# A decoder layer on one core: the stretch between the mixing product and the experts is put in a new order

## The chip, the cores and the metric

One Trainium2 chip, one of its cores. The metric is the time of one execution of the whole program in device microseconds (us); less is better. Of the kernel before there are three timed executions and one profiled execution, of which all rows come. An execution's time is a little longer than its span, which runs from the first to the last instruction.

## What is computed

One decoder layer for 320 tokens (256 of a prompt, 64 of eight samples), width 1024, in fp32:

```
u = x @ w_in
mix = concat(A, B, C) @ w_out      # conv module, sparse attention, retention
h = LN(alpha*x + mix)
y = LN(alpha*h + MoE(h) + (p @ w_ple) * sigmoid(h @ w_plg))

logits = h @ w_router + b_router   # 32 experts
top_v, top_e = top_k(logits, 4); gate = softmax(top_v)
hu = h @ w_up[e] + b_up[e]         # 2048 columns, g even, u odd
act = (clip(u) + 1) * g * sigmoid(1.702 g)
MoE = sum over the 4 of gate * (act @ w_down[e] + b_down[e])
```

`p` has 256 columns. A token's place within its expert (its rank) is the number of earlier tokens that chose the same expert.

## The kernel before, in words

The five engines have each its own written order of work (one block per engine in `build`), held together by semaphores. A PSUM job is one bank's worth of TensorE output. `jobs()` (L111) lists all jobs in order; a job's bank is its place in the list modulo 8, `open_bank` waits until the job eight places before was emptied, `full` and `freed` wait for a job to be computed or emptied. So the list must follow TensorE's order, and a late emptying holds the eighth job behind it. Tokens are handled in three tiles `m` of 128, 128 and 64; products with 1024 columns are two jobs `c` of 512 columns.

Around the change the order is:

- TensorE ends the retention products (L779 to L792), waits for the normalised conv and retention rows, turns them (jobs `mx`, L793), then the mix `wo` for the three tiles (L807), the turns of h (`hT`, L815), the router (L825), the gate and embedding products of tile 0 (`plg`, `ple`, L836, L845; 8 and 2 products for each `c`), ranks and count for all tiles (L846 to L858), gate and embedding of tiles 1 and 2, the turn of the gate matrix G (`GT`), and the six down-bias products (`bd`, L868), each an fp32 product of 32 rows. Then the stream begins with the turn of the first expert's rows (`turn_x`, L876, into banks 6 and 7).
- VectorE adds x to the mix and makes h by a layer norm (L1547), copies hT out of PSUM (L1560), clears small buffers (L1567), chooses the experts tile by tile (L1572), does the first gated embedding (L1585), makes the slot numbers for all tiles at once (L1602 to L1616), then count, G, the other gated embeddings, and adds the bias products (L1643).
- ScalarE takes the square roots of the norms (L979), the exponentials of the chosen logits, and the sigmoids of the gates (L1101). Each change of function loads a table.
- POOL waits for `flat_ready` (L1835), writes the 320 x 4 entries into a slot table in DRAM by twelve indirect DMAs (L1840), loads the table (L1843) and gathers the rows of h for the first expert (L1850).
- SP's queue loads weights and small tensors in program order (L441 to L478). Chunk 4 of expert 0 lies over `ln`, chunk 5 over hT, so the latter waits for the last gate job (L477).

The stream (32 experts, or more rounds if one has over 128 tokens) takes each expert's weights in 12 chunks of 1 MB. Six chunk buffers are in flight: SP loads chunk s + 6 when VectorE has made the low half of chunk s (`next_weights`, L480). ScalarE copies a chunk to `w_hi` in a rounded fp32 form that TensorE takes at its fast rate (L1114, in the loop L1152), VectorE makes the rest `w_lo = w - w_hi` (L1660), and TensorE sums high x high, (for experts with over 64 tokens) low x high, and high x low (L905). The rows are split in the same way into `x_hi` (L1120) and `x_lo` (L1665). `w_plg`, `w_ple` and the late constants lie in the same memory as `w_hi`, `w_lo` and `x_split` (L174 to L222):

```
w_plg = Cut(0, 4 * SLOT, early_part).take(KT, D)
w_ple = Cut(4 * SLOT, 5 * SLOT, early_part).take(2, D)
```

That is why ScalarE waits for `chunk_used` to be raised by VectorE (L1655) behind its last bias addition, before it writes the first `w_hi`. At the start of the stream VectorE makes three low halves, then the low half of the rows (L1759), on which TensorE's first product waits.

## Time and profile before

| | us |
|---|---|
| median of the three timed executions | 1750.04 (1747.75 to 1750.27) |
| profiled execution | 1752.75 |
| its span | 1751.1 |
| TensorE busy | 1496.4 (85%) |
| VectorE busy | 1288.8 (74%) |
| ScalarE busy | 1000.4 (57%) |
| POOL busy | 304.8 (17%) |
| granted TensorE clock, mean | 0.897 of full speed |

PE is TensorE, PEld its weight loads, DVE VectorE, ACT ScalarE; L533 is the helper `mm`, L536 the helper `turn`, L1208 and L987 the helper `take`. An fp32 product or turn may stand as two records (48 products as x96); a turn as one. In a timeline a line gives start, length, engine, line, operation and shapes, and in brackets how long the engine was idle before it and what ended that. In windows a line gives the stretch, its length, the busy us of PE, PEld, DVE, ACT and POOL, then the granted clock (1.00 is 2.4 GHz, 0.50 is 1.2 GHz), the DMA engines' share and GB/s. In the chain of waits a line gives start, length and what held the program there.

### The profile page before, as it was taken

The page shows a single profiled execution, that of the slowest core. Times are in us where ns is not written, and L with a number is a line of the kernel's source. Part 1 is how long each engine was busy: PE and PEld are TensorE (multiplying, and loading weights), DVE is VectorE, ACT ScalarE, POOL GpSimd, SP SyncE. Part 2 cuts the span into 40 slices and gives each one's busy share as a digit, 9 for nine tenths or more (in the row PEclk, how much of TensorE's full clock was granted, in tenths as well). Part 3 has the DMA queues.
Part 4 walks back from the last instruction along what each step waited for, and adds up shares of the span by engine and source line. Part 5 has one row for each costly group of instructions (what it writes and reads, how often), then busy time and mean ns, then how long its engine had stood idle before and what let it go on. Part 6 is the DMA issues. An engine that isn't in the chain of part 4 may idle for free.

```text
span 1751.1 us, 22646 instructions
## 1 busy us (share of the span) xinstructions
PE 1496.4 (85%) x6955; PEld 1155.0 (66%) x6956; DVE 1288.8 (74%) x1315; ACT 1000.4 (57%) x865; POOL 304.8 (17%) x416
## 2 busy tenths in 40 slices
PE   5982878859987899999999999999999999999850
PEld 3761667633536677777877777777887778778740
DVE  0337553763426899999889999999977997898836
ACT  0011332510105788888668878878756886787620
POOL 5304888600120000100100010000000001000000
PEclk8996775759887999999999999999988999999975
DMA  9985352321317899999979999999967999799732
GB/s 353 350 244 145 91 215 97 88 91 51 136 49 268 335 380 387 388 386 388 357 286 387 385 391 379 388 385 390 386 243 285 382 391 360 272 397 385 268 140 82
DMA packets 123834, 498.26 MB, mean 285 GB/s; under 512 B 20945, under 2 KB 46114, under 8 KB 89522
## 3 DMA queue, kind: packets, MB, share of 16 engines
q1 hardware_dynamic: 103026, 454.30, 68.5%
q0 software_dynamic: 14768, 29.16, 4.9%
q10 hardware_dynamic: 5984, 14.11, 2.3%
q8 instruction: 28, 0.46, 0.1%
q14 instruction: 28, 0.23, 0.0%
HBM read 499.17 MB, written 26.25 MB: 300 GB/s over the span
## 4 chain that ended last, share of the span: by engine, by line
PE 54%; DVE 17%; issue 12%; ACT 7%; SPq 5%; DMA 3%; DVEq 1%; ACTq 0%; POOL 0%; POOLq 0%
PE psum L533 51%; DVE w_lo L1660 8%; ACT w_hi L1152 5%; SPq L390 4%; PE psum L536 3%; DMA arena<-in_w_up 1%; DMA early<-in_pages 1%; DVE arena L1716 1%; DVE arena L1785 1%; DVE arena L1335 1%; DVE arena L1208 1%; DVE arena L1336 1%; DVE arena L1237 1%; SPq L387 0%; ACT arena L1029 0%
## 5 line engine op out<-in xcount | busy, mean ns | idle before, releaser
L1660 DVE TENSOR_TENSOR w_lo<-arena,w_hi 128x2048 fp32r<-128x2048 f32 x384 | 860.7, 2285 | 63.6 <-ACT w_hi L1152 51.1
L1152 ACT ACTIVATE w_hi<-arena 128x2048 fp32r<-128x2048 f32 x376 | 715.2, 1917 | 237.3 <-PE psum L533 236.9
L533 PE MATMUL psum<-w_hi,x_split 128*128 128x512 f32 x2208 | 581.9, 398 | 18.0 <-DVE x_split L1672 9.5
L533 PEld LDWEIGHTS psum<-w_hi,x_split 128*128 128x128 f32 x2208 | 417.5, 191 | 105.4 <-issue 18.7
L533 PE MATMUL psum<-w_lo,x_split 128*128 128x512 f32 x1536 | 433.8, 405 | 49.0 <-DVE w_lo L1660 44.2
L533 PE MATMUL psum<-arena 128*128 128x64 f32 (+11 forms) x2270 | 424.4, 365 | 52.2 <-DMA arena<-in_w_in 18.7
L533 PEld LDWEIGHTS psum<-arena 128*128 128x128 f32 (+5 forms) x2270 | 334.3, 217 | 144.2 <-issue 82.5
L533 PEld LDWEIGHTS psum<-w_lo,x_split 128*128 128x128 f32 x1536 | 282.8, 191 | 154.8 <-DVE w_lo L1660 100.8
L1856 POOL DMA_INDIRECT y_dram<-y_part,arena x32 | 49.6, 1551 | 1046.4 <-ACT y_part L1135 954.7
L536 PE MATMUL psum<-arena 128*128 128x128 f32 (+4 forms) x501 | 81.9, 318 | 77.3 <-ACT arena L1035 30.3
L536 PEld LDWEIGHTS psum<-arena 128*128 128x128 f32 (+4 forms) x501 | 67.1, 160 | 93.9 <-issue 60.6
L1237 DVE TENSOR_REDUCE arena<-early 128x32 f32<-128x2048 f32 x16 | 35.8, 2281 | 107.1 <-DMA early<-in_pages 107.1
L1812 POOL TENSOR_SCALAR arena<-arena,conv_w 128x256 f32<-128x256 f32 (+1 forms) x120 | 84.3, 703 | 11.8
L1813 POOL TENSOR_TENSOR arena<-arena 128x256 f32<-128x256 f32 (+1 forms) x120 | 67.4, 561 | 10.0
L1130 ACT ACTIVATE arena<-psum 128x512 f32<-128x512 f32 x128 | 65.4, 597 | 4.5 <-PE psum L533 3.9
L1003 ACT ACTIVATE arena<-psum 128x320 f32<-128x320 f32 x23 | 10.1, 437 | 91.7 <-PE psum L533 91.4
L533 PE MATMUL psum<-early,arena 128*128 128x512 f32 (+1 forms) x152 | 61.9, 611 | 0.0
L1208 DVE COPY arena<-psum 128x128 f32<-128x128 f32 (+5 forms) x69 | 30.3, 450 | 36.2 <-PE psum L536 23.1
L1850 POOL DMA_INDIRECT arena<-h_dram,arena x32 | 39.6, 1239 | 67.7 <-PE psum L536 54.1
L982 ACT ACTIVATE arena<-arena 128x1 f32<-128x1 f32 (+1 forms) x6 | 1.2, 203 | 82.2 <-DVE arena L1217 82.2
L533 PEld LDWEIGHTS psum<-early,arena 128*128 128x128 f32 (+1 forms) x152 | 24.2, 171 | 34.4 <-issue 34.3
L1672 DVE TENSOR_TENSOR x_split<-psum,x_split 128x512 fp32r<-128x512 f32 x27 | 18.7, 691 | 36.9 <-ACT x_split L1122 36.9
(204 smaller groups left out, 758.0 us busy)
## 6 DMA issues: line engine op xcount, KB each, us to landing
arena<-in_w_up SPq DMA_DIRECT2D x256, 1024.0 KB, 7.5
arena<-in_w_down SPq DMA_DIRECT2D x128, 1024.0 KB, 6.9
early<-in_pages SPq DMA_DIRECT2D x160, 128.0 KB, 2.8
arena<-in_w_in ACTq DMA_DIRECT2D x23, 512.0 KB, 7.3
arena<-in_pages POOLq DMA_DIRECT2D x32, 128.0 KB, 7.6
early<-in_pages POOLq DMA_DIRECT2D x32, 128.0 KB, 6.5
arena<-in_pages SPq DMA_DIRECT2D x32, 128.0 KB, 2.2
early<-in_w_plg SPq DMA_DIRECT2D x1, 4096.0 KB, 14.3
```

What stands on the lines that cost most here:

```text
L390: eng.dma_start(dst[:, bass.ds(k * 1024 + n * 256, 256)], A["pages"][bass.ds(page, 1), :, part * 256:part * 256 + 256].rearrange("a p n -> ...
L533: return TE.matmul(out, lhsT, rhs, start=start, stop=stop, skip_group_check=True)
L536: return TE.transpose(out, in_, ident[0:in_.shape[0], 0:in_.shape[0]])
L1130: SE.activation(hu[0:CAP, n * 512:n * 512 + 512], psum[0:CAP, n, :], ACT.Copy).then_inc(hu_ready, 1)
L1152: SE.activation(w_hi[:, (8 + t) % 3], chunk_in[(8 + t) % 6], ACT.Copy).then_inc(hi_ready, 1)
L1208: last = VE.tensor_copy(dst, src)
L1237: last = VE.tensor_reduce(cm[:, b, kind].rearrange("p (a b) -> p a b", b=2), cmp_slot[:, b % 2, :, kind].rearrange("p a (b s) -> p a b s", ...
L1660: VE.tensor_tensor(w_lo[:, at], chunk_in[buf], w_hi[:, at].bitcast(f32), SUB).then_inc(lo_ready, 1)
L1812: seen(GE.tensor_scalar(tmp, src(t), conv_w[:, k, t:t + 1], None, MUL))
L1813: seen(GE.tensor_tensor(dst, dst, tmp, ADD))
L1850: pool.indirect_dma_start(out=xg, out_offset=None, in_=h_dram, in_offset=bass.IndirectOffsetOnAxis(ap=slots[:, i, 0:1].bitcast(u32), axis= ...
L1856: pool.indirect_dma_start(out=y_dram, out_offset=bass.IndirectOffsetOnAxis(ap=slots[:, i, 1:2].bitcast(u32), axis=0), in_=y_rows, in_offse ...
```

## The change

Bank list and order are rewritten; buffers move so that the embedding's input can be loaded before the mix.

- The embedding product (`ple`) goes ahead of the turns of the mix, on all three tiles; ScalarE copies it to SBUF. pT is loaded as soon as the prompt attention has ended.
- Turns of h, router, choice, ranks and slot numbers are done per tile, between the mix products of the other tiles as far as they come; ScalarE instead of VectorE copies hT.
- POOL starts writing slots after the first tile's numbers.
- The gate products follow ranks and count. The third tile's goes behind the turn of the first expert's rows, and the split of these rows ahead of the stream.
- G and the down bias are laid out three times on 96 rows (high, low, high against high, high, low) in the rounded form, so each bias product is one fast pass.
- The clearing memsets move ahead of the layer norms.

The diff, cut (indentation taken off; the moves of buffers and the new semaphores left out):

```diff
...
-out += [("ri", 0), ("ri", 1), ("rS_s", 0), ("rS_s", 1)] + [("mx", m) for m in range(3)]
-out += [("wo", m, c) for m in range(3) for c in range(2)]
-out += [("hT", m, c) for m in range(3) for c in range(2)]
-out += [("router", m) for m in range(3)]
-out += [(w, 0, c) for c in range(2) for w in ("plg", "ple")]
-out += [("rank", m) for m in range(3)] + [("count",)]
-out += [(w, m, c) for m in range(1, 3) for c in range(2) for w in ("plg", "ple")]
-out += [("GT",)] + [("bd", m, c) for m in range(3) for c in range(2)]
+out += [("ri", 0), ("ri", 1), ("rS_s", 0), ("rS_s", 1)]
+out += [("ple", m, c) for m in range(3) for c in range(2)] + [("mx", m) for m in range(3)]
+out += [("wo", 0, 0), ("wo", 0, 1), ("wo", 1, 0), ("wo", 1, 1), ("hT", 0, 0), ("hT", 0, 1), ("wo", 2, 0), ("wo", 2, 1)]
+out += [("hT", 1, 0), ("hT", 1, 1), ("router", 0), ("router", 1), ("hT", 2, 0), ("hT", 2, 1), ("rank", 0), ("router", 2)]
+out += [("rank", 1), ("rank", 2), ("count",), ("plg", 0, 0), ("plg", 0, 1), ("GT",), ("plg", 1, 0), ("plg", 1, 1)]
+out += [("bd", m, c) for m in range(3) for c in range(2)] + [("plg", 2, 0), ("plg", 2, 1)]
...
 y_rows = y_part[:, 0:D]
...
 y_tok = [arena[:, 0:2 * SLOT], arena[:, 2 * SLOT:4 * SLOT]]
...
+full(sp, ("po", 1, 3))
+sp.dma_start(pT, A["pT"]).then_inc(pT_in, 16)
...
-sp.dma_start(bdn[0:NE, :], A["b_down"]).then_inc(moe_in, 16)
...
+    sp.dma_start(bdn[n * NE:(n + 1) * NE, :], A["b_down"]).then_inc(moe_in, 16)
 sp.dma_start(entries, A["entries"]).then_inc(entries_in, 16)
...
 weights(0, 4)
-full(sp, ("ple", 2, 1))
...
     close(last, job)
+pe.wait_ge(ple_in, 16)
+pe.wait_ge(pT_in, 16)
+for m in range(3):
+    for c in range(2):
+        job = ("ple", m, c)
+        open_bank(pe, job)
+        for k in range(2):
+            last = mm(ps(job)[0:MT[m], :], pT[:, k, tok(m)], w_ple[:, k, c * 512:c * 512 + 512], k == 0, k == 1)
...
     job = ("rank", m)
     open_bank(pe, job)
+    pe.wait_ge(mask_ready, m + 1)
     for j in range(m + 1):
         w = const("lower") if j == m else ones
         last = mm(ps(job)[0:MT[m], 0:NE], w[0:MT[j], 0:MT[m]], Mk[0:MT[j], j], j == 0, j == m)
     close(last, job)
...
+def embedding_gate(m):
+    for c in range(2):
+        job = ("plg", m, c)
+        open_bank(pe, job)
+        for k in range(KT):
+            last = mm(ps(job)[0:MT[m], :], hT[:, k, tok(m)], w_plg[:, k, c * 512:c * 512 + 512], k == 0, k == KT - 1)
+        close(last, job)
+mixed_out(0)
+mixed_out(1)
+turn_h(0)
+mixed_out(2)
+turn_h(1)
+pe.wait_ge(moe_in, 16 * 6)
+router(0)
+router(1)
+turn_h(2)
+ranks(0)
+router(2)
+ranks(1)
+ranks(2)
 job = ("count",)
 open_bank(pe, job)
 for j in range(3):
     last = mm(ps(job)[:, 0:NE], ones[0:MT[j], :], Mk[0:MT[j], j], j == 0, j == 2)
 close(last, job)
-gated_embedding(1)
-gated_embedding(2)
+pe.wait_ge(plg_in, 16)
+embedding_gate(0)
 job = ("GT",)
 open_bank(pe, job)
 pe.wait_ge(G_ready, 1)
 for m in range(3):
-    last = turn(ps(job)[0:NE, tok(m)], G[0:MT[m], m])
+    last = turn(ps(job)[0:3 * NE, tok(m)], G[0:MT[m], m].rearrange("p a b -> p (a b)"))
 close(last, job)
-freed(pe, ("GT",))
+embedding_gate(1)
+pe.wait_ge(gates_ready, 1)
+pe.wait_ge(bias_ready, 1)
 for m in range(3):
     for c in range(2):
         job = ("bd", m, c)
         open_bank(pe, job)
-        close(mm(ps(job)[0:MT[m], :], GTs[0:NE, tok(m)], bdn[0:NE, c * 512:c * 512 + 512], True, True), job)
-for job in list(JOB)[-8:]:
-    freed(pe, job)
+        close(mm(ps(job)[0:MT[m], :], gate_parts[:, tok(m)], bias_parts[:, c * 512:c * 512 + 512], True, True), job)
...
+last_on = {bank(job): job for job in JOB}
+gates_left = [("plg", 2, c) for c in range(2)]
+for k in (6, 7):
+    assert last_on[k] not in gates_left
+    freed(pe, last_on[k])
+turn_x(0)
+embedding_gate(2)
+for k in range(6):
+    freed(pe, last_on[k])
 pe.wait_ge(items_ready, 1)
 n_items = pe.value_load(items_i[0:1, 0:1], min_val=NE, max_val=NI)
 stream(0)
...
+act.wait_ge(rows_out, 16 * 13)
+for m in range(3):
+    for c in range(2):
+        job = ("ple", m, c)
+        take(job, (ple[m][0:MT[m], c * 512:c * 512 + 512], ps(job)[0:MT[m]]))
...
+root(6, rstd2)
+take_h(0)
+root(7, rstd2)
+take_h(1)
+root(8, rstd2[0:MT[2]])
+take_h(2)
+act.wait_ge(moe_in, 16 * 6)
+act.wait_ge(states_out, 32)
+SE.activation(bias_parts, bdn[0:3 * NE], ACT.Copy).then_inc(bias_hi, 1)
...
-            freed(act, ("ple", m, 0) if c else ("ple", m - 1, 1))
+            act.wait_ge(sig_e, 2 * m + c)
...
+squash_gate(0)
+squash_gate(1)
+act.wait_ge(rows_out, 16 * 13)
+rows_copy(0)
+squash_gate(2)
...
-    rows_copy(i0)
+    if r:
+        rows_copy(i0)
...
+dve.wait_ge(conv_out, 48)
+for t in (idxf, g4, rank, onehot, weighted):
+    last = VE.memset(t, 0.0)
+seen(last)
+VE.memset(xg, 0.0).then_inc(xg_clear, 1)
+seen(VE.memset(gsum, 1.0))
...
-dve.wait_ge(h_ready, 3)
-full(dve, ("wo", 2, 1))
-for m in range(3):
-    for c in range(2):
-        job = ("hT", m, c)
-        M = MT[m]
-        take(job, (hT[:, 4 * c:4 * c + 4, m * 128:m * 128 + M], ps(job).rearrange("p (k n) -> p k n", k=4)[:, :, 0:M]))
-dve.wait_ge(moe_in, 16 * 5)
...
+dve.wait_ge(moe_in, 16 * 6)
...
+round_step = float(NE - CAP * NI)
+def place(m):
+    M, job = MT[m], ("rank", m)
+    full(dve, job)
+    VE.tensor_tensor(weighted[0:M, m], onehot[0:M, m], ps(job)[0:M, 0:NE].unsqueeze(1).to_broadcast([M, TOPK, NE]), MUL)\
+        .then_inc(bank_free[bank(job)], 1)
+    freed(dve, job)
+    at = rank[0:M, m]
+    seen(VE.tensor_reduce(at, weighted[0:M, m], AX, ADD))
+    VE.tensor_scalar(past1[0:M, m], at, CAP - 0.5, round_step, ALU.is_gt, MUL)
+    VE.tensor_scalar(past2[0:M, m], at, 2 * CAP - 0.5, round_step, ALU.is_gt, MUL)
+    seen(VE.scalar_tensor_tensor(out=flat[0:M, m], in0=at, scalar=float(NI), in1=idxf[0:M, m], op0=MUL, op1=ADD))
+    seen(VE.tensor_tensor(flat[0:M, m], flat[0:M, m], past1[0:M, m], ADD))
+    seen(VE.tensor_tensor(flat[0:M, m], flat[0:M, m], past2[0:M, m], ADD))
+    VE.tensor_copy(flat_i[0:M, m], flat[0:M, m]).then_inc(flat_ready, 1)
+choose(0)
+choose(1)
+place(0)
+choose(2)
+place(1)
+place(2)
...
-        s = sg[0:M, 0:512]
-        job = ("ple", m, c)
-        full(dve, job)
-        VE.tensor_tensor(acc[0:M, m, cols], s, ps(job)[0:M], MUL).then_inc(bank_free[bank(job)], 1)
-        freed(dve, job)
+        freed(dve, ("ple", m, c))
+        VE.tensor_tensor(acc[0:M, m, cols], sg[0:M, 0:512], ple[m][0:M, cols], MUL).then_inc(sig_e, 1)
+        dve.wait_ge(sig_e, 2 * m + c + 1)
         seen(VE.scalar_tensor_tensor(out=acc[0:M, m, cols], in0=h[0:M, m, cols], scalar=ALPHA,
                                      in1=acc[0:M, m, cols], op0=MUL, op1=ADD))
...
+def last_gated_embedding():
+    M, m = MT[2], 2
+    for c in range(2):
+        cols = slice(c * 512, c * 512 + 512)
+        freed(dve, ("plg", m, c))
+        VE.tensor_tensor(ple[m][0:M, cols], sg[0:M, 0:512], ple[m][0:M, cols], MUL).then_inc(sig_e, 1)
+        dve.wait_ge(sig_e, 2 * m + c + 1)
+        VE.tensor_tensor(acc[0:M, m, cols], acc[0:M, m, cols], ple[m][0:M, cols], ADD)
...
-gated_embedding(0)
-for m in range(3):
-    M, job = MT[m], ("rank", m)
-    full(dve, job)
-    VE.tensor_tensor(weighted[0:M, m], onehot[0:M, m], ps(job)[0:M, 0:NE].unsqueeze(1).to_broadcast([M, TOPK, NE]), MUL)\
-        .then_inc(bank_free[bank(job)], 1)
-for m in range(3):
-    freed(dve, ("rank", m))
-seen(VE.tensor_reduce(rank.rearrange("p m k -> p (m k)"), by_choice(weighted), AX, ADD))
-round_step = float(NE - CAP * NI)
-VE.tensor_scalar(past1, rank, CAP - 0.5, round_step, ALU.is_gt, MUL)
-VE.tensor_scalar(past2, rank, 2 * CAP - 0.5, round_step, ALU.is_gt, MUL)
-seen(VE.scalar_tensor_tensor(out=flat, in0=rank, scalar=float(NI), in1=idxf, op0=MUL, op1=ADD))
-seen(VE.tensor_tensor(flat, flat, past1, ADD))
-seen(VE.tensor_tensor(flat, flat, past2, ADD))
-VE.tensor_copy(flat_i[:, :, :], flat).then_inc(flat_ready, 1)
...
-VE.tensor_reduce(G, weighted.rearrange("p m k e -> p m e k"), AX, ADD).then_inc(G_ready, 1)
-VE.memset(xg, 0.0).then_inc(xg_clear, 1)
+seen(VE.tensor_reduce(G[:, :, 0], weighted.rearrange("p m k e -> p m e k"), AX, ADD))
+VE.tensor_copy(G[:, :, 1:3], G[:, :, 0:1].to_broadcast([128, 3, 2, NE])).then_inc(G_ready, 1)
+dve.wait_ge(bias_hi, 1)
+third = slice(2 * NE, 3 * NE)
+VE.tensor_tensor(bias_parts[third], bdn[third], bias_parts[third].bitcast(f32), SUB).then_inc(bias_ready, 1)
+gated_embedding(0)
+full(dve, ("GT",))
+gates = ps(("GT",))[:, 0:NT]
+VE.tensor_copy(gate_parts, gates[0:3 * NE]).then_inc(gates_hi, 1)
+dve.wait_ge(gates_hi, 1)
+second = slice(NE, 2 * NE)
+VE.tensor_tensor(gate_parts[second], gates[second], gate_parts[second].bitcast(f32), SUB).then_inc(gates_ready, 1)
+dve.wait_ge(gates_ready, 1)
+VE.memset(r1[:, 6:7], 0.0).then_inc(bank_free[bank(("GT",))], 1)
 gated_embedding(1)
-gated_embedding(2)
-take(("GT",), (GTs[0:NE], ps(("GT",))[0:NE, 0:NT]))
...
-        VE.tensor_tensor(a, a, ps(job)[0:M], ADD).then_inc(bank_free[bank(job)], 1)
+        if m < 2:
+            VE.tensor_tensor(a, a, ps(job)[0:M], ADD).then_inc(bank_free[bank(job)], 1)
+        else:
+            VE.scalar_tensor_tensor(out=a, in0=h[0:M, m, c * 512:c * 512 + 512], scalar=ALPHA, in1=ps(job)[0:M],
+                                    op0=MUL, op1=ADD).then_inc(bank_free[bank(job)], 1)
         freed(dve, job)
+for m in range(3):
+    add_bias_rows(m)
...
-    rows_low(i0, is_many(i0))
+    if r:
+        rows_low(i0, is_many(i0))
...
+rows_low(0, is_many(0))
+last_gated_embedding()
...
-pool.wait_ge(flat_ready, 1)
 pool.wait_ge(entries_in, 16)
 pool.wait_ge(slots_clear, 16)
 for m in range(3):
+    pool.wait_ge(flat_ready, m + 1)
...
```

## Rows read from the trace of the kernel before

**Rows 1.** windows of the stream: busy us by engine, PEclk, DMA share, GB/s

```profile
...
520.00:553.00 33.00, 20.85 (x80) 15.74 (x80) 21.25 (x15) 17.97 (x14) 0.99 (x1) 0.73 0.58 226
...
652.00:685.00 33.00, 31.20 (x152) 25.07 (x151) 31.03 (x22) 27.90 (x21) 2.80 (x2) 1.00 1.00 387
...
```

**Rows 2.** waits of SP's queue, 560 to 1600 us (total, times, longest)

```profile
...
SPq L465 <- DVE w_lo L1660: 818.0, 350, 17.2
```

**Rows 3.** the chain of waits, 440 to 560 us (start, us, what)

```profile
...
442.41 65.33 PE psum L533 x186
...
523.26 1.92 ACT w_hi L1114
...
```

**Rows 4.** timeline of TensorE, 355 to 560 us (start, us, ...)

```profile
...
388.61 2.56 PE L536 MATMUL psum<-arena 128*128 128x128 f32 x12 [13.16 <-DVE arena L1536]
391.09 43.31 PE L533 MATMUL psum<-arena 128*128 128x512 f32 x96
434.33 1.97 PE L536 MATMUL psum<-arena 128*128 128x128 f32 x16
...
442.41 8.85 PE L533 MATMUL psum<-arena 128*128 128x32 f32 x48 [0.37 <-DVE arena L1208]
451.19 19.80 PE L533 MATMUL psum<-early,arena 128*128 128x512 f32 x40
470.82 2.23 PE L533 MATMUL psum<-arena 128*128 128x32 f32 x18
472.98 34.74 PE L533 MATMUL psum<-early,arena 128*128 128x512 f32 x80
...
509.83 10.06 PE L533 MATMUL psum<-arena 32*128 32x512 f32 x12 [1.62 <-DVE arena L1208]
521.79 1.97 PE L536 MATMUL psum<-arena 128*128 128x128 f32 x8 [1.89 <-issue]
533.20 2.07 PE L533 MATMUL psum<-w_hi,x_split 128*128 128x512 f32 x4 [9.45 <-DVE x_split L1672]
...
541.85 1.07 PE L533 MATMUL psum<-w_lo,x_split 128*128 128x512 f32 x4
...
```

**Rows 5.** windows of 5 us around the change

```profile
...
370.00:375.00 5.00, 5.00 (x31) 2.67 (x29) 2.62 (x7) 0.10 (x1) 0.00 (x0) 0.50 0.01 3
...
390.00:395.00 5.00, 5.00 (x12) 2.34 (x11) 1.73 (x6) 0.00 (x0) 0.00 (x0) 0.55 0.54 174
395.00:400.00 5.00, 5.00 (x13) 2.28 (x12) 0.00 (x0) 0.00 (x0) 0.00 (x0) 1.00 0.67 229
...
510.00:515.00 5.00, 5.00 (x7) 1.97 (x8) 1.68 (x3) 0.00 (x0) 0.00 (x0) 0.56 0.36 151
...
```

**Rows 6.** timeline of VectorE, 355 to 560 us

```profile
...
439.60 1.22 DVE L1557 TENSOR_TENSOR arena<-arena 64x1024 f32<-64x1024 f32 x1
...
446.11 0.19 DVE L1575 TENSOR_TENSOR arena<-psum,arena 128x32 f32<-128x32 f32 x1 [0.35 <-PE psum L533]
...
447.45 0.37 DVE L1583 TENSOR_REDUCE arena<-arena 128x32 f32<-128x128 f32 x1
...
511.28 0.69 DVE L1649 TENSOR_TENSOR arena<-arena,psum 128x512 f32<-128x512 f32 x1 [1.51 <-PE psum L533]
...
525.20 6.69 DVE L1660 TENSOR_TENSOR w_lo<-arena,w_hi 128x2048 fp32r<-128x2048 f32 x3 [2.06 <-ACT w_hi L1114]
...
539.02 11.21 DVE L1660 TENSOR_TENSOR w_lo<-arena,w_hi 128x2048 fp32r<-128x2048 f32 x5 [6.53 <-ACT w_hi L1114]
...
```

**Rows 7.** timeline of ScalarE, 355 to 560 us

```profile
...
388.65 1.28 ACT L982 ACT_TABLE_LOAD   x1
...
460.73 0.60 ACT L1108 ACTIVATE arena<-psum 128x512 f32<-128x512 f32 x1 [6.83 <-PE psum L533]
...
```

**Rows 8.** POOL: slot writes by line, then its timeline

```profile
...
L1840 POOL DMA_INDIRECT slot_dram<-arena,flat_i x12: 897/958/1161, 475.2 to 489.4; - x12
...
497.04 1.06 POOL L1850 DMA_INDIRECT arena<-h_dram,arena  x1 [4.79 <-DMA arena<-slot_dram]
...
```

More of the change, by code:

```diff
@@ L476, in _ @@
             weights(0, 4)
-            full(sp, ("ple", 2, 1))
+            full(sp, ("plg", 2, 1))
             weights(0, 5)
@@ L823, in _, with router @@
                     close(last, job)
-            pe.wait_ge(moe_in, 16 * 5)
-            for m in range(3):
+            def router(m):
                 job = ("router", m)
@@ L832, in _, with ranks @@
                 close(last, job)
-            pe.wait_ge(plg_in, 16)
-            pe.wait_ge(ple_in, 16)
-            def gated_embedding(m):
-                for c in range(2):
-                    for what, w, x, K in (("plg", w_plg, hT, KT), ("ple", w_ple, pT, 2)):
-                        job = (what, m, c)
-                        open_bank(pe, job)
-                        for k in range(K):
-                            last = mm(ps(job)[0:MT[m], :], x[:, k, tok(m)], w[:, k, c * 512:c * 512 + 512], k == 0, k == K - 1)
-                        close(last, job)
-            gated_embedding(0)
-            pe.wait_ge(mask_ready, 3)
-            for m in range(3):
+            def ranks(m):
                 job = ("rank", m)
                 open_bank(pe, job)
+                pe.wait_ge(mask_ready, m + 1)
                 for j in range(m + 1):
@@ L853, in _ @@
                 close(last, job)
+            def embedding_gate(m):
[4 more added lines that the diff above has]
+                        last = mm(ps(job)[0:MT[m], :], hT[:, k, tok(m)], w_plg[:, k, c * 512:c * 512 + 512], k == 0, k == KT - 1)
+                    close(last, job)
+            mixed_out(0)
[11 more added lines that the diff above has]
+            ranks(2)
             job = ("count",)
@@ L1100, in _, with squash_gate @@
                 SE.activation(g4[0:M, m], top8[0:M, m, 0:4], ACT.Exp, bias=neg_top[0:M, m:m + 1], accum_out=gsum[0:M, m:m + 1]).then_inc(top_exp, 1)
-            for m in range(3):
+            def squash_gate(m):
                 M = MT[m]
@@ L1557, in _, with choose @@
                 VE.tensor_tensor(h[0:M, m], h[0:M, m], ln[0:M, 1], ADD).then_inc(h_ready, 1)
[L1558 to L1570 removed]
+            dve.wait_ge(moe_in, 16 * 6)
             numbers = const("iota")[:, 0:NE]
[L1572 removed]
+            def choose(m):
                 M, job = MT[m], ("router", m)
```

54 lines of the change are left out of this document (24 added, 30 removed).

## The prediction

> **What bounds the kernel now.** I read the stream of experts first, then the stretch that the change rewrites. In the windows of the stream VectorE is busy 31.0 of 33.0 us and the clock is full; the queue that loads the weights waits for VectorE's low halves 350 times, 818 us in all [rows 1, 2]. So the stream is paced by the split on VectorE, with the DMA engines close behind (share 1.00, 387 GB/s). The change leaves the stream alone: what it can win is the moment at which the stream starts, and how it fills. That moment is the first w_hi copy, at 523.26 [rows 3]: w_plg lies where w_hi and w_lo go, so no split can start before the last gate product. Ahead of it the chain of waits is TensorE without a gap for 65 us [rows 3]. The TensorE timeline says what fills these: idle 13.16 us before the mix is turned (375.45 to 388.61), mix products from 391.09 to 434.33, then turns to 436.3 and idle for 4.6 us until the third tile of h at 439.60 + 1.22 = 440.82, router, gate and embedding products, down-bias products, the turn of the first expert's rows at 521.79 and the first stream product only at 533.20 [rows 4, 6].
>
> **Prices.** An fp32 product stands as two records. Of the 40 products at 472.98 each takes 34.74 / 40 = 0.87 us at the full clock; I take 0.86, since 48 x 0.86 = 41.3 and the 43.31 us from 391.09 leave 2.0 for a start at the half clock (0.55 up to 395, then 1.00) [rows 4, 5]. A job of eight products is 6.9 us, twice that at 1.2 GHz. A router product took 8.85 / 24 = 0.37 at half, a rank product 2.23 / 9 = 0.25 at full. Eight turns take 2.0 us at half, 1.0 at full. The chain from a finished pair of mix jobs to its h is 440.82 - 434.4 = 6.4 us.
>
> **The new order, step by step.**
> 1. *Embedding product in the gap.* Its 12 products follow the retention products at 375.45. The clock there is half [rows 5]; I charge 2.0 us as at 391: 12 x 0.86 + 2.0 = 12.3, end 387.8, under the 388.6 at which the mix may be turned. So they cost nothing, 0.8 us of cover left. ScalarE copies them out (6 x 0.60 us, the eviction in [rows 7]) after its last sigmoid at 388.6; the third mix turn needs the first of these banks, at 389.3, about when it comes. The load of pT is moved up on SP, behind the last prompt output and ahead of a wait that ends at 376, so it holds nobody; two more 128 KB loads of the down bias go to an idle queue. With TensorE warm the turns are 1 us shorter and the mix starts at 390.4 at full clock instead of 391.09 at half: 2.7 us won.
> 2. *Mix.* Tiles 0 and 1 end at 404.2 and 418.0; h(0) is ready at 410.6, its turns take 1.0; tile 2 ends at 432.8, h(1)'s turns at 433.8. The copies of hT move from VectorE to ScalarE, in front of the next root: tile 0's copies end by 419.8 and tile 1's by 434.6, and the roots are wanted at 420.6 and 435.4. No cost. The clearing memsets, with xg's, go into VectorE's wait of over 6 us for the first mix job.
> 3. *Router, ranks.* Routers 0 and 1 at 0.25 x 8 = 2.0 each fit into the wait for h(2), 439.2. Then turns to 440.2; choose(0) takes 1.7 us (446.11 to 447.82 [rows 6]) and ends at 440.9; router(2) runs 441.3 to 443.3, or 444.3 at half; place(0) I estimate at 1.9 (eight small operations where choose has seven), so choose(2) ends at 446.2, ranks and count at 448. TensorE idles in pieces of 0.5 to 2.5 us here, so I take the clock to be half at the end. Before, the first gate started at 451.19 with ranks, count (2.2) and the embedding (10.4) still to come.
> 4. *Gates 0 and 1, product of the bias.* Gate 0: 448 + 13.8 + 2.3 = 464.1. The 2.3 is the half clock again. The rows of G have long been there (place(2) 450.1, count and G about 5 more, in between the bias split), turns to 464.6, gate 1 to 478.4. The down-bias product becomes six products in the fast form; four of such take 1.07, so 1.6 us to 480.0, against 10.06 at 509.83, where the clock had fallen [rows 4, 5].
> 5. *First rows turned early.* The turn waits for the fifth bias eviction. VectorE comes from gate 1's last eviction: 478.4 + 0.7 + 2 x 0.7 = 480.5, then five at 0.72 (0.69 each [rows 6]) = 484.1. TensorE idles 4.1 us, a new wait, and I charge the half clock: turns to 486.1, gate 2 13.8 + 2.3 = 502.2, its sigmoid 0.6. First w_hi at 502.8, against 523.26: 20.5 us earlier. The rows are there: the slots' writes took 15.0 us on POOL for twelve and 6.8 more to the gather [rows 8]; from 444.5 that is 459.6 and 466.4, landing within 9.6, so 476 at the latest.
> 6. *Fill.* Before, VectorE made three low halves, then those of the rows, and waited 6.53 us because TensorE started at 533.20; the eighth ended at 550.2 [rows 6]. Now TensorE starts with the first w_hi at 504.7 and the eight run nearly back to back: 504.7 + 8 x 2.25 + 0.8 for a stall at the fourth = 523.5. So the fill gives 26.7 - 20.5 = 6.2 more. The late part of gate 2's embedding on VectorE (1.4 us behind its last sigmoid) ends before the first w_hi does. On ScalarE the copy of the first rows now waits for their turn at 486 with gate 2's sigmoids queued behind it, and these are wanted at 495 at the earliest. The load of chunk 5, held by the last gate product, starts at 502 and is wanted at 514; a load took under 10.
>
> **Sum.** 550.2 - 523.5 = 26.7 us, and the stream behind is taken to be the same, shifted. The profiled execution took 1752.75, the median of the runs is 2.7 below: 1752.75 - 26.7 - 2.7 = 1723.3. I say 1723.
>
> **Unknown costs.** The fast-form bias product: below by 0, above by the old 10.06; I take 1.6, nearest in form to the stream's. What a pause of 0.5 to 2.5 us does to the clock: below nothing (full through the stream), above a fall each time; I charged three falls at 2.0 to 2.3. A copy of G, the gates' split (0.5 each) and the bias split: below 0, above 3 us, hidden by 12 us of gate product; uncovered they would add those 3.
>
> ScalarE now copies between square roots. The trace shows copies behind an exponential or a sigmoid without a load and a load of 1.28 us at a change of function [rows 7], but no copy between two roots. The Trainium skill (ScalarE: Activation LUTs, Table sets: the hidden batching unit) says to batch calls by set, which speaks against this order, and also that copies are in every set. By the first alone a load each way would stand before h(2)'s root and its copy, up to 2.6 us; by the second nothing. No row here decides between them, so 2.6 us stay in the range.
>
> **Rivals.** *The loads set the pace.* Then only their start counts: load 6 leaves behind the first low half, 527.5 before, 507.0 now, 20.5 us, time 1729.5. For it: share 1.00, 12.58 MB at 387 GB/s is 32.5 of some 33 us. Against: the queue waits for VectorE [rows 2], and while the pipe fills the share is 0.58 [rows 1]. Chance 0.10. The Trainium skill (DMA: Bandwidth & Descriptors, Where 436 GB/s comes from) has about 358 GB/s as the limit of one core's HBM side, by which the loads would be the bound; the trace shows 387, so the measurement decides against that figure.
> *The embedding product overruns its gap.* At half clock throughout, as the clock was at 370 [rows 5], it takes 20.6, ends at 396.1, and the mix starts at 398.6: 8.2 less won, 1731.5. Against: dense products raised the clock within 4 us at 391. Chance 0.08.
> *The clock does not fall in the new pauses.* Then 2 + 2.3 + 2.3 + 1 come back: 1715.5. For: at 439 it fell only after 4.66 idle. Against: the 1.6 us before 509.83 were enough. Chance 0.10.
> *Slower: the clock stays low.* The ranks' small products and pauses keep it at 1.2 GHz and the gates don't raise it: six jobs cost 6 x 6.9 - 4.6 = 36.8, more than is won: 1760. It decides from 4 slow jobs on. For: 370 to 375 shows a busy TensorE at 0.50. Against: the gates at 451.19 rose. Chance 0.03.
> *The change doesn't do what it says:* the early turn waits for the gather and the order is the old one. It needs 8 us more on POOL's path; each one then counts whole; 1723 to 1733. Chance 0.03.
>
> **Numbers.** The forecast has 0.66. Range 1714 to 1732: it takes in the warm clock, the loads' pace and the overrun. The measurement tells 0.2% (3.5 us) from no change; all cases but the slow clock and a part of the unforeseen win more, so 0.95 faster, 0.02 same, 0.03 slower.
>
> **What would show it.** Right: no TensorE gap at 376 to 388; first gate near 448; bias products of some 0.27 us; first w_hi near 503, the eighth low half near 523.5, and later items shifted by the same 27 us. Wrong: the mix starting after 392; a granted clock of 0.50 for more than 5 us of gate products; the gather ending a wait; a stream whose DMA share stays at 1.00 with w_hi waiting for loads; or a shift that shrinks along the stream.

## The result, and the profile after

| | before | after |
|---|---|---|
| median of the timed executions (5 and 5) | 1749.85 (1747.75 to 1750.27) | 1719.95 (1708.54 to 1722.52) |
| ratio, 95% interval | | 0.9833 [0.9803, 0.9863] |
| span of the profiled execution | 1751.1 | 1706.7 |
| last retention product ends | 375.45 | 362.99 |
| first `w_hi`, and from the retention's end | 523.26, 147.81 | 489.42, 126.43 |
| eighth low half ends, and from the retention's end | 550.23, 174.78 | 509.23, 146.24 |
| from there to the end | 1200.9 | 1197.5 |

The forecast of 1723 is 3 us above the median. The profiled execution of after is the fastest of its five: it was 12.5 us ahead when the retention ended, in code that the diff leaves alone. The windows of that part tell why. Before:

```profile
260.00:280.00 20.00, 19.27 (x88) 18.47 (x87) 1.86 (x4) 1.19 (x2) 18.00 (x23) 0.50 0.01 5
280.00:300.00 20.00, 14.66 (x85) 11.84 (x84) 8.08 (x40) 5.79 (x18) 17.90 (x24) 0.50 0.51 210
```

After:

```profile
260.00:280.00 20.00, 16.80 (x143) 15.88 (x141) 6.55 (x30) 2.45 (x8) 18.00 (x23) 0.84 0.31 118
280.00:300.00 20.00, 15.12 (x80) 9.55 (x82) 14.36 (x50) 12.09 (x45) 18.00 (x23) 0.67 0.24 103
```

The clock (third column from the right) was 0.84 and 0.67 where it had been 0.50. Of the fourteen profiles of this study three show 0.84 and 0.67 there, and their retention ends at 363 to 364; the other eleven show 0.50 or a little more at one of the two places, and there it ends at 371 to 377. The same kernel shows both. So I measure each kernel by its **stretch**, from the last retention product to the end of the eighth low half, 174.8 us before, and by the rest behind that; a median carries this luck.

TensorE's timeline of after, whole from the retention products to the first stream product, answers to [rows 4]:

```profile
361.07 1.92 PE L533 MATMUL psum<-arena 64*64 64x512 f32 x4
362.92 12.90 PE L533 MATMUL psum<-early,arena 128*128 128x512 f32 x24
376.14 1.46 PE L536 MATMUL psum<-arena 128*128 128x128 f32 x12 [0.32 <-DVE arena L1590]
377.82 27.70 PE L533 MATMUL psum<-arena 128*128 128x512 f32 x64 [0.21 <-DVE arena L1262]
405.36 1.04 PE L536 MATMUL psum<-arena 128*128 128x128 f32 x8
406.32 13.95 PE L533 MATMUL psum<-arena 128*64 128x512 f32 x32
420.20 1.09 PE L536 MATMUL psum<-arena 128*128 128x128 f32 x8
421.13 3.66 PE L533 MATMUL psum<-arena 128*128 128x32 f32 x32
426.73 1.11 PE L536 MATMUL psum<-arena 64*128 64x64 f32 x8 [1.95 <-DVE arena L1617]
428.45 3.45 PE L533 MATMUL psum<-arena 128*128 128x32 f32 x22 [0.60 <-DVE arena L1632]
433.14 2.51 PE L533 MATMUL psum<-arena 128*64 128x32 f32 x12 [1.25 <-DVE arena L1632]
435.58 15.71 PE L533 MATMUL psum<-early,arena 128*128 128x512 f32 x32
451.12 0.57 PE L536 MATMUL psum<-arena 128*96 128x128 f32 x3
451.63 14.00 PE L533 MATMUL psum<-early,arena 128*128 128x512 f32 x32
465.06 1.95 PE L533 MATMUL psum<-x_split 96*128 96x512 f32 x6
471.47 1.94 PE L536 MATMUL psum<-arena 128*128 128x128 f32 x8 [4.46 <-DVE arena L1726]
473.34 15.55 PE L533 MATMUL psum<-early,arena 128*64 128x512 f32 x32
491.90 0.49 PE L533 MATMUL psum<-w_hi,x_split 128*128 128x512 f32 x1 [3.01 <-ACT w_hi L1175]
```

The 13.16 us of idle time of [rows 4] have shrunk to 0.32: the embedding's 24 records fill them. The mix starts 14.83 us behind the retention (15.64 before) and its 32 products for two tiles take 0.87 each, the full clock's price. The new wait of 4.46 stands before the early turn, ended by the bias additions (L1726). VectorE's timeline of after, for [rows 6]:

```profile
467.80 2.86 DVE L1726 TENSOR_TENSOR arena<-arena,psum 128x512 f32<-128x512 f32 x4
470.69 1.40 DVE L1728 SCALAR_TENSOR_TENSOR arena<-arena,psum 64x512 f32<-64x512 f32 x2
491.35 17.88 DVE L1743 TENSOR_TENSOR w_lo<-arena,w_hi 128x2048 fp32r<-128x2048 f32 x8 [0.40 <-ACT w_hi L1175]
```

Eight low halves stand in one row of 17.88. Before, three and five of them stood 7.1 us apart (531.89 to 539.02), 6.53 of it idle. ScalarE's timeline, for [rows 7]:

```profile
406.00 1.08 ACT L1019 ACTIVATE arena<-psum 128x512 f32<-128x512 f32 x2 [11.28 <-PE psum L536]
408.24 0.20 ACT L1014 ACTIVATE arena<-arena 128x1 f32<-128x1 f32 x1 [1.16 <-DVE arena L1271]
420.89 1.09 ACT L1019 ACTIVATE arena<-psum 128x512 f32<-128x512 f32 x2 [12.46 <-PE psum L536]
422.94 0.20 ACT L1014 ACTIVATE arena<-arena 64x1 f32<-64x1 f32 x1 [0.96 <-DVE arena L1271]
```

Copies (L1019) and roots (L1014) follow each other and no table load stands between them.

### The profile page after: what moved, and what is told of

It is laid out like the page before. It is cut to its first block, busy times and chain, and to the rows that moved or that the text cites. A ratio compares the mean times of both kernels' runs of the same rounds, so it can differ in the third digit from the quotient of the medians.

```text
span 1706.7 us, 22653 instructions
## 1 busy us (share of the span) xinstructions
PE 1470.8 (86%) x6949; PEld 1136.5 (67%) x6950; DVE 1289.7 (76%) x1327; ACT 1007.1 (59%) x878; POOL 306.2 (18%) x416
## 4 chain that ended last, share of the span: by engine, by line
PE 50%; DVE 18%; issue 13%; ACT 8%; SPq 6%; DMA 5%; DVEq 1%; ACTq 0%; POOL 0%; POOLq 0%
PE psum L533 47%; DVE w_lo L1743 9%; ACT w_hi L1205 5%; SPq L388 4%; PE psum L536 3%; DMA arena<-in_w_up 3%; DMA early<-in_pages 1%; DVE arena L1799 1%; DVE arena L1871 1%; DVE arena L1262 1%; DVE arena L1390 1%; DVE arena L1389 1%; DVE arena L1291 1%; ACT arena L1183 1%; SPq L385 1%
## 5 line engine op out<-in xcount | busy, mean ns | idle before, releaser
L533 PE MATMUL psum<-arena 128*128 128x64 f32 (+10 forms) x2258 | 398.5, 352 | 50.9 <-DMA arena<-in_w_in 17.0
L533 PEld LDWEIGHTS psum<-arena 128*128 128x128 f32 (+4 forms) x2258 | 316.9, 207 | 134.3 <-issue 76.6
L536 PEld LDWEIGHTS psum<-arena 128*128 128x128 f32 (+4 forms) x501 | 66.0, 158 | 81.3 <-issue 37.3
L533 PE MATMUL psum<-early,arena 128*128 128x512 f32 (+1 forms) x152 | 65.5, 634 | 0.0
L1262 DVE COPY arena<-psum 128x128 f32<-128x128 f32 (+5 forms) x62 | 26.2, 435 | 32.7 <-PE psum L536 21.1
L1019 ACT ACTIVATE arena<-psum 128x512 f32<-128x512 f32 (+6 forms) x32 | 15.9, 517 | 52.0 <-PE psum L536 51.9
```

The costliest lines, as they stand in the source:

```text
L533: return TE.matmul(out, lhsT, rhs, start=start, stop=stop, skip_group_check=True)
L536: return TE.transpose(out, in_, ident[0:in_.shape[0], 0:in_.shape[0]])
L1262: last = VE.tensor_copy(dst, src)
```

## The experiments

All use the order of the change unless said otherwise. Shown together first:

| kernel | first `w_hi` | stretch | fill | rest | median (all) | ratio to before |
|---|---|---|---|---|---|---|
| before | 147.8 | 174.8 | 27.0 | 1200.9 | | |
| change, again | 126.7 | 146.5 | 19.8 | 1198.0 | 1720.3 (1716.2 to 1722.1) | 0.9839 [0.9797, 0.9881] |
| change, again_2 | 126.7 | 146.5 | 19.8 | 1198.0 | 1719.9 (1710.0 to 1723.5) | 0.9844 [0.9804, 0.9883] |
| embedding behind the ranks | 139.1 | 159.0 | 19.8 | 1197.7 | 1726.9 (1722.0 to 1736.5) | 0.9893 [0.9849, 0.9936] |
| choice behind the whole mix | 132.0 | 151.8 | 19.8 | 1193.4 | 1718.3 (1711.0 to 1723.2) | 0.9835 [0.9808, 0.9861] |
| turn late | 118.7 | 146.3 | 27.6 | 1194.4 | 1714.1 (1705.1 to 1720.7) | 0.9804 [0.9747, 0.9861] |
| fp32 bias product | 126.9 | 146.5 | 19.6 | 1197.5 | 1721.0 (1708.9 to 1722.3) | 0.9828 [0.9774, 0.9882] |
| last gate split (n1) | 119.8 | 139.7 | 19.8 | 1197.1 | 1708.2 (1704.9 to 1713.9) | 0.9771 [0.9727, 0.9815] |
| n1 with fp32 bias | 127.2 | 146.8 | 19.6 | 1199.5 | 1715.0 (1705.7 to 1724.7) | 0.9789 [0.9743, 0.9834] |
| n1, gate ahead (n2) | 116.1 | 135.9 | 19.8 | 1197.4 | 1711.2 (1708.3 to 1712.1) | 0.9781 [0.9757, 0.9806] |
| n2 again | 116.0 | 135.8 | 19.8 | 1194.5 | 1707.4 (1703.0 to 1711.0) | 0.9786 [0.9751, 0.9821] |
| short low halves | 127.0 | 146.8 | 19.8 | 1153.8 | 1676.4 (1675.1 to 1677.7) | 0.9613 [0.9507, 0.9719] |
| half loads | 126.7 | 146.5 | 19.8 | 1195.2 | 1718.3 (1717.9 to 1718.8) | 0.9853 [0.9746, 0.9960] |

The first `w_hi` and the stretch count from the retention's end; fill is from the first `w_hi` to the eighth low half. These four come from the one profiled execution of each kernel; the ratios are to runs of the kernel before on the same chip. The change's stretch came out at 146.2, 146.5 and 146.5 in three profiles, so half a microsecond of stretch can be told. The rest is told less finely: in the two profiles of the same kernel n2 it is 1197.4 and 1194.5. The medians are of 2 to 6 executions each, whose highest and lowest lie 1 to 19 us apart.

**The change once more, unchanged.**

> The changed kernel once more, untouched. Its profiled execution took 1708.5 us where its other four took 1719.7 to 1722.5, and 12.5 us of that difference to the kernel before had been gained before the retention products ended, in code that the change doesn't touch. Theory A: these 12 us are TensorE's clock in the attention part, luck of one execution. Then this run's times are 1718 to 1723 (now and then one near 1708), and the stretch from the end of the retention products to the end of the eighth low half is 146 us again (174.8 before). Theory B: the change itself made the early part shorter. Then times near 1708.

> The kernel of the change once more, unchanged, beside the version below on one chip. Stretch from the last retention product to the eighth low half 146.2 to 146.5 us, as in the two profiles of it; median 1720 give or take the 12 us that the part ahead of the stretch takes more or less from run to run.

As expected: 146.5 twice, medians 1720.3 and 1719.9.

**The embedding product back behind ranks and count.** The twelve products and ScalarE's six copies are moved:

```diff
-out += [("ple", m, c) for m in range(3) for c in range(2)] + [("mx", m) for m in range(3)]
+out += [("mx", m) for m in range(3)]
...
-out += [("rank", 1), ("rank", 2), ("count",), ("plg", 0, 0), ("plg", 0, 1), ("GT",), ("plg", 1, 0), ("plg", 1, 1)]
+out += [("rank", 1), ("rank", 2), ("count",)]
+out += [("ple", m, c) for m in range(3) for c in range(2)] + [("plg", 0, 0), ("plg", 0, 1), ("GT",), ("plg", 1, 0), ("plg", 1, 1)]
```

> Undoes one part: the embedding product stands behind ranks and count instead of in the gap ahead of the mix; all else as in the changed kernel (stretch 146.3 us from the end of the retention products to the end of the eighth low half). Theory A, the prediction's step 1: the product is 10.3 us on the path there, the mix starts 0.8 us later and cold (2.0 us), and the product rather than the first gate pays the half clock behind the ranks: 13 us longer, stretch 159 to 160. Theory B: later pauses take part of it up (the wait for the bias evictions, the gather), 8 us or less.

The stretch grew by 12.4 to 12.7 us, to the lower end of the 159 to 160 expected. TensorE's timeline shows the embedding and the first gate as one run of 28 products, 0.87 each at full clock and 2.5 over:

```profile
437.65 26.82 PE L534 MATMUL psum<-early,arena 128*128 128x512 f32 x56
464.31 0.57 PE L537 MATMUL psum<-arena 128*96 128x128 f32 x3
```

So of the parts that were undone alone the filled gap is the largest gain. The warmer start of the mix belongs to it: without it the mix starts 15.6 us behind the retention (14.8 in the change), and its 32 products for two tiles take 28.46 instead of 27.70.

**All turns, routers and choices behind the whole mix.**

```diff
-mixed_out(1)
-turn_h(0)
-mixed_out(2)
-turn_h(1)
+mixed_out(1)
+mixed_out(2)
+turn_h(0)
+turn_h(1)
+turn_h(2)
...
-place(0)
-choose(2)
+choose(2)
+place(0)
```

> Undoes one part: turns of h, router, choice, ranks and slot numbers come behind the whole mix, each for all three tiles in turn, as before the change; all else as in the changed kernel. Theory A: two tiles' turns and routers no longer fill the wait for the third tile's h, and the routers run at the half clock: the first gate starts 4.5 to 5.5 us later, stretch 151 to 152. Theory B: the wait for the third tile and the ranks' pauses are the same in both orders, under 2 us. Theory C: slots written later make the gather hold the early turn, over 8 us.

The stretch is 5.3 to 5.6 us longer, as expected. The wait for the third tile of h is filled with less and stands at 4.57 in TensorE's timeline (1.95 in the change), and the 27 products behind it (routers and first ranks) take 0.38 each, the price at the half clock:

```profile
426.92 1.11 PE L536 MATMUL psum<-arena 64*128 64x64 f32 x8 [4.57 <-DVE arena L1617]
427.97 10.30 PE L533 MATMUL psum<-arena 128*128 128x32 f32 x54
```

Its median of 1718.3 is not above the change's. In its one profile (1711.0 us) the retention ends at 364.05, with the clock of 0.84 and 0.67 ahead of it, and the rest is 1193.4, 4.1 to 4.6 us shorter than in the change; its other three executions have no trace. So the 5.3 to 5.6 us are shown in the stretch, not in the medians.

**The turn and split of the first rows late, as before.**

```diff
-for k in (6, 7):
-    assert last_on[k] not in gates_left
-    freed(pe, last_on[k])
-turn_x(0)
 embedding_gate(2)
-for k in range(6):
+for k in range(8):
     freed(pe, last_on[k])
...
+turn_x(0)
```

> Undoes one part: the first rows are turned, copied and split behind the last gate product, inside the stream's start, as before the change. Theory A: what the early turn wins in the fill (26.9 us from the first w_hi to the eighth low half before, 19.8 now) it pays nearly back with the pause, the turn and the cold clock in front of the last gate (4.5 + 1.9 + 1.6 = 8.0 us): the first w_hi comes 7 to 8 us earlier, the eighth low half within 2 us of now, time within 2 us. Theory B, the prediction's pricing: the fill's 6 to 7 us were a gain of their own: 5 to 7 us slower.

The stretch is the same to 0.3 us: the first `w_hi` comes 7.9 us earlier and the fill is 7.8 longer. TensorE's timeline:

```profile
475.46 1.95 PE L533 MATMUL psum<-x_split 96*128 96x512 f32 x6
477.34 13.95 PE L533 MATMUL psum<-early,arena 128*64 128x512 f32 x32
492.98 1.09 PE L536 MATMUL psum<-arena 128*128 128x128 f32 x8 [1.69 <-issue]
501.75 2.06 PE L533 MATMUL psum<-w_hi,x_split 128*128 128x512 f32 x4 [7.68 <-DVE x_split L1748]
```

And VectorE's, with the old 6.5 us of idle time between low halves back:

```profile
493.75 6.69 DVE L1736 TENSOR_TENSOR w_lo<-arena,w_hi 128x2048 fp32r<-128x2048 f32 x3 [0.40 <-ACT w_hi L1169]
500.36 0.68 DVE L1748 TENSOR_TENSOR x_split<-psum,x_split 128x512 fp32r<-128x512 f32 x1
507.56 2.29 DVE L1736 TENSOR_TENSOR w_lo<-arena,w_hi 128x2048 fp32r<-128x2048 f32 x1 [6.52 <-ACT w_hi L1169]
```

Within the stretch the early turn costs what it saves: 4.46 of pause, 1.94 of turn and 1.6 of a slower last gate (15.55 against 13.95) are 8.0.

The whole time does not say the same. Beside the change on the same chip the late turn's median is 6.2 us lower (1714.1 against 1720.3), where I expected the two within 2; the four executions of each overlap. In its profile the rest is 3.1 to 3.6 us shorter, and most of that arises at one place, the third expert's first products. TensorE's timeline there, of the change and of the late turn:

```profile
558.06 1.70 PE L533 MATMUL psum<-w_hi,x_split 128*128 128x512 f32 x4 [2.10 <-issue]
567.12 1.19 PE L533 MATMUL psum<-w_hi,x_split 128*128 128x512 f32 x4 [1.41 <-issue]
```

Behind the pause of 2.10 the clock was 0.66 for 5 us, behind the 1.41 it stayed at 1.00, and the 25th low half ends 59.3 to 60.0 us behind the eighth in the change's three profiles and 56.9 here. What sets the length of this pause no run shows, so whether the order or chance made it shorter stays open. The early turn is not shown to win anything, and may cost some us.

**The bias product in fp32, 32 rows, as before.**

```diff
-close(mm(ps(job)[0:MT[m], :], gate_parts[:, tok(m)], bias_parts[:, c * 512:c * 512 + 512], True, True), job)
+close(mm(ps(job)[0:MT[m], :], y_part[0:NE, 2 * D + m * 128:2 * D + m * 128 + MT[m]], bdn[0:NE, c * 512:c * 512 + 512], True, True), job)
```

> Undoes one part: the down-bias product is again one fp32 product of 32 rows for each job. Theory A: with jobs of 0.86 us at full clock VectorE, free only at 2.7 us into them, empties the fifth bank at nearly the same moment, so nothing to 3 us are lost (3 where the clock falls at once as it did before the change). Theory B, the prediction's pricing: 10.06 instead of 1.6 to 2 us, 8 us slower.

The six products take 6.68 instead of 1.95 and the stretch stays at 146.5, the lower end of what I expected. They fill the pause that the evictions would leave: the turn starts 109.2 us behind the retention, against 108.5.

**The last gate split around the early turn (n1).** One job of the last gate fills the pause:

```diff
+embedding_gate(2, (0,))
 for k in (6, 7):
     freed(pe, last_on[k])
 turn_x(0)
-embedding_gate(2)
+embedding_gate(2, (1,))
```

and ScalarE's copy of the rows goes between the two sigmoids.

> The first half of the last tile's gate product goes ahead of the turn of the first rows, the second half behind it. Theory A: TensorE's pause of 4.5 us before that turn (it waits for VectorE to empty the bias banks) is time on the path, so 6.9 us of gate product laid into it take 4.4 us off and some 1.5 more by the kept clock: 5 to 6.5 us less than the changed kernel, and no pause of over 1 us between the bias products and the end of the gate. Theory B: VectorE's work behind the evictions (two clearings, the rows' low half, the embedding) would hold the first w_hi anyway: less than 1 us.

Stretch 139.7, 6.6 to 6.9 less than the change, a little over the 5 to 6.5 expected. TensorE has no gap here, and both jobs of the last gate run at full clock:

```profile
477.50 1.96 PE L533 MATMUL psum<-x_split 96*128 96x512 f32 x6
479.39 7.08 PE L533 MATMUL psum<-early,arena 128*64 128x512 f32 x16
486.40 1.09 PE L536 MATMUL psum<-arena 128*128 128x128 f32 x8
487.43 7.08 PE L533 MATMUL psum<-early,arena 128*64 128x512 f32 x16
```

**n1 with the fp32 bias product.** Both edits together.

> The split last gate (stretch 139.65) with the down-bias product in one fp32 pass of 32 rows. In the order of the change that form cost nothing (146.5 against 146.2 to 146.5), since TensorE waits for VectorE's evictions behind it. Theory A: without that wait the form is on the path: 6.7 us instead of 2.0, so 4.7 longer, stretch 144.4. Theory B: the form costs nothing in any order: 139.7.

7.2 us more than n1, expected were 4.7. The products' own 4.6 are there; 2.3 more stand in the gate job behind them:

```profile
479.38 6.57 PE L533 MATMUL psum<-arena,y_part 32*128 32x512 f32 x12
485.89 9.41 PE L533 MATMUL psum<-early,arena 128*64 128x512 f32 x16
495.22 1.09 PE L536 MATMUL psum<-arena 128*128 128x128 f32 x8
```

Its windows (second column busy PE, third from the right the clock) show that the clock fell while TensorE was busy throughout:

```profile
479.00:486.00 7.00, 7.00 (x15) 2.06 (x14) 4.81 (x7) 0.60 (x1) 0.00 (x0) 0.84 0.00 0
486.00:491.00 5.00, 5.00 (x7) 1.46 (x8) 2.57 (x5) 0.00 (x0) 0.00 (x0) 0.54 0.01 2
```

So the fast form is worth nothing in the change and 7 us once the pause is gone. The other way round holds too: with the fp32 form the split wins nothing (146.8 against 146.5), since the slow products already fill the pause. Either edit alone leaves the stretch as it is; together they take 6.8 us off.

**n1, and the first gate job of tile 0 ahead of the third tile's turns (n2).**

```diff
 router(1)
+embedding_gate(0, (0,))
 turn_h(2)
...
-embedding_gate(0)
+embedding_gate(0, (1,))
```

> The split last gate, and in addition the first half of tile 0's gate product goes ahead of the turns of the third tile of h, where TensorE pauses for 1.95 and 0.60 us. Theory A: these two pauses and the cold clock of the first gate go, the pause of 1.25 us before the last ranks stays: 3 to 5.5 us less than the split alone, stretch 134 to 136.6. Theory B: the chain through the third tile's router, choice and slots becomes the bound (the gather), no gain or a loss.

> The version with the last gate split around the early turn and the first gate job of tile 0 ahead of the third tile's turns, once more, against the change on the same chip. Theory (the stretch alone decides, what it wins arrives whole at the end): stretch 135.9 to 136.2 and a median 10 us below the change's, 1708 to 1712. Rival (the stream gives it back, since its start is nearer to the first weights and rows): stretch the same, the rest behind the eighth low half longer than 1201, median less than 5 us below the change's.

Stretch 135.9 and 135.8, 3.7 to 3.9 less than n1. The wait for h(2) is filled; one of 1.45 before the last ranks stays, and the half gate behind it still runs slow (9.35 against 7.11):

```profile
437.57 7.11 PE L533 MATMUL psum<-early,arena 128*128 128x512 f32 x16
444.62 0.71 PE L536 MATMUL psum<-arena 64*128 64x64 f32 x8
449.02 2.46 PE L533 MATMUL psum<-arena 128*64 128x32 f32 x12 [1.45 <-DVE arena L1635]
451.42 9.35 PE L533 MATMUL psum<-early,arena 128*128 128x512 f32 x16
```

Beside the change on the same chip its median is 12.5 us lower (1707.4 against 1719.9), 10.7 of it by stretch; what it wins isn't given back (rest 1194.5 against 1198.0). The 1707.4 fell below the 1708 to 1712 that I expected. It beats both kernels and is the best version found; n1's median of 1708.2 is level with it, but its stretch is 3.7 to 3.9 longer.

**Short low halves.** In the loop over the items each low half is taken of 1536 of the 2048 columns.

```diff
-VE.tensor_tensor(w_lo[:, at], chunk_in[buf], w_hi[:, at].bitcast(f32), SUB).then_inc(lo_ready, 1)
+VE.tensor_tensor(w_lo[:, at, 0:n], chunk_in[buf][:, 0:n], w_hi[:, at, 0:n].bitcast(f32), SUB).then_inc(lo_ready, 1)
...
-low(s + t, (8 + t) % 3, (8 + t) % 6)
+low(s + t, (8 + t) % 3, (8 + t) % 6, 1536)
```

> Order of the change; in the loop over the expert items each low half is taken of 1536 of the 2048 columns only (a quarter of the low halves' values is left out), some 310 instructions of about 2.28 us becoming about 1.7. Question: what paces the stream behind the eighth low half, the part of the time (1197 to 1201 us) that the change carries along unchanged. Theory A (VectorE paces, the loads are just behind): between 600 and 800 us VectorE is busy 188 of 200 us and the loads keep the queues at a share of 1.00 with 387 GB/s, so the rest falls by 10 to 25 us until the loads bind alone. Theory B (the weight loads pace): the queues are full already, the rest stays within 3 us and VectorE's busy time between 600 and 800 us falls from 188 to about 150. Theory C (TensorE paces, busy 189 of 200): as B, and its busy share stays at 189 whatever is done to VectorE.

**Half loads.** Each weight chunk's load brings half of its bytes.

```diff
-sp.dma_start(dst, src).then_inc(w_here[buf], 16)
+if c < 8:
+    sp.dma_start(dst[:, 0:1024], src[:, 0:1024]).then_inc(w_here[buf], 16)
+else:
+    sp.dma_start(dst[:, 0], src[:, 0]).then_inc(w_here[buf], 16)
```

> Order of the change; of every weight chunk only one half of its bytes is loaded (the other half of the weights is left out, the splits and products run over what lies in the buffers). Theory A (VectorE paces): the rest behind the eighth low half stays within 5 us of 1197 to 1201. Theory B (the weight loads pace): the DMA share falls from 1.00 to about 0.5 and the rest falls by tens of us, to where VectorE (188 of 200 us busy) or TensorE (189 of 200) is full: some 5 per cent, 50 to 60 us. Theory C (TensorE paces): within 5 us, as A; this run and the one with short low halves tell A, B and C apart together. Ahead of the eighth low half nothing waits for a load now, so the stretch from the last retention product to it stays at 146 us under each.

The window of 600 to 800 us (busy PE, PEld, DVE, ACT, POOL, then clock, DMA share, GB/s) of the change as it is:

```profile
600.00:800.00 200.00, 189.36 (x917) 152.00 (x917) 188.46 (x127) 169.35 (x121) 16.78 (x12) 1.00 1.00 387
```

with short low halves:

```profile
600.00:800.00 200.00, 195.13 (x969) 160.96 (x968) 160.04 (x135) 172.24 (x126) 14.09 (x14) 1.00 1.01 405
```

and with half loads:

```profile
600.00:800.00 200.00, 189.25 (x919) 151.78 (x919) 188.56 (x128) 169.64 (x122) 16.87 (x12) 1.00 0.60 198
```

With half the bytes the rest is 1195.2, 2.3 to 2.8 below the change's (1197.5 to 1198.0) and far from the 50 to 60 us of the theory that loads pace. The little that it is shorter arises where the late turn's did: the pause ahead of the third expert's first products is 1.05 us, the clock stays full behind it, and the 25th low half ends 56.9 us behind the eighth.

```profile
568.46 1.19 PE L536 MATMUL psum<-w_hi,x_split 128*128 128x512 f32 x4 [1.05 <-issue]
```

With low halves of 1.76 us the rest fell by 44 us, more than the 10 to 25 of my theory A, and TensorE has 969 records of products in 200 us instead of 917. So VectorE paces the stream. With the short low halves it no longer does: TensorE is then busy 195 of 200 us and the queues are full (1.01). My size was off because I took 387 GB/s for the loads' limit, and they went up to 405.

## Why the prediction came out right

Times from the end of the retention products, forecast (from 375.45) against the profile of after (from 362.99):

| step of the prediction | forecast | measured |
|---|---|---|
| 1 embedding ends; mix starts | 12.4; 15.0 | 12.8; 14.8 |
| 2 third mix tile ends | 57.4 | 57.3 |
| 3 third tile's turns; first gate starts | 63.8; 72.6 | 63.7; 72.6 |
| 4 bias products end | 104.6 | 104.0 |
| 5 early turn; gather issued; first `w_hi` | 108.7; 91.0; 127.4 | 108.5; 91.5; 126.4 |
| 6 eighth low half | 148.1 | 146.2 |

**Steps 1 to 3** hold within half a microsecond. The embedding product costs nothing (undone: 12.4 to 12.7 us), and the per-tile choice brings the first gate to where it was put. "TensorE idles in pieces of 0.5 to 2.5 us here" stands in the timeline as 1.95, 0.60 and 1.25, and the gate behind them cost 15.71, which is 13.8 and 1.9: the fall I charged at 2.3.

**Step 4** gave 1.6 for the bias products, the value nearest to the stream's; they took 1.95. As a term of the sum it is right, but read as "what the fast form is worth" it would mislead: the slow form costs nothing in this order (146.5 with it). What I think won is the place of the bias products, ahead of the last gate. Before, 15.5 us lay between the last gate product (472.98 + 34.74 = 507.7 [rows 4]) and the first `w_hi`; in the kernel with the late turn it is 0.5 (491.29 to 491.82).

**Steps 5 and 6.** The pause (4.1, measured 4.46), the turn and the slow last gate came as written, and so did the fill: the forecast was 20.5 + 6.2, measured 21.4 + 7.2. I sized the fill at 20.7 with a stall of 0.8 that didn't come. That "the fill gives" 6.2 more hid what the experiment showed: the same order had paid 8.0 for it. The early turn won nothing net in the stretch, and the working held all terms needed to see it: 4.1 + 2 + 2.3 = 8.4 paid, against 6.2 won. So the total came out right with a part in it that I took for a gain and that is none.

**The sum.** Forecast 26.7 to the eighth low half; the stretch shrank by 28.5, and the medians by 29.9 (1749.85 to 1719.95). The 1.8 us of difference are 0.5 in the last gate (charged 16.1, took 15.55), 0.9 in the fill and 0.4 in small pieces. The shift arrived whole at the end: the rest was 1200.9 in the one profile before and 1197.5 to 1198.0 after. Of the 28.5, undoing shows 12.4 to 12.7 for the embedding, 5.3 to 5.6 for the per-tile choice and 0 each for the turn and the fast form, each undone alone in the full order. The early turn makes the pause in which the slow form's cost hides, and these two were not undone together. The remaining 10 I put down mainly to the place of the bias products: what lay between the last gate product and the first `w_hi` shrank from 15.5 to 0.5, and 1.95 came in ahead of the gate, which is 13, less what the new order's pauses and slow clock cost. That place was not moved alone, and the moved memsets and the copies of hT on ScalarE were not undone, so this part is argued from the timelines and not shown.

**Rivals.** *The loads set the pace*: fallen by the half loads; nor did the gain stop at the 20.5 us of the loads' start. *The embedding product overruns its gap*: the clock was 0.76 from 365 to 370 and 1.00 behind that, and the 12 products took 12.90 us, 2.6 more than 12 x 0.86, where I charged 2.0; fallen. *The clock does not fall in the new pauses*: it fell behind the 4.46 (last gate 15.55, in n1 14.16) and behind the 1.95 to 1.25; fallen. My argument that "the 1.6 us before 509.83 were enough" is weaker than I took it to be, though: in n1 with fp32 bias the clock fell during the same six fp32 products with no pause ahead of them, so the pause before 509.83 need not have been the cause. *Slower, the clock stays low* and *the change doesn't do what it says*: the three gates took 15.71, 14.00 and 15.55, not twice 13.8, and the gather was issued at 454.46, 17 us ahead of the turn; fallen.

**The table loads**, 2.6 us left in the range, cost nothing: between roots and copies there is no load, so of the two sentences in the Trainium skill (ScalarE: Activation LUTs, Table sets: the hidden batching unit) the one that copies are in every set is the one that the trace bears out here. The Trainium skill (DMA: Bandwidth & Descriptors, Where 436 GB/s comes from) gives about 358 GB/s as one core's limit at HBM, worked out as half of a stack's 716 GB/s for two cores. For this program, which runs on one core, it is no limit: 387 GB/s were measured in the change and 405 GB/s with short low halves.
